# Next layer's first loads requested in the expert loop, PE turning each normalised tile at once, ACT scaling the rows

## The diff under test

`ring` and a semaphore now live for the whole kernel. `load_ahead` requests the parameters and the first two weight slots of a layer: layer 0's in setup, layer 1's in layer 0's expert loop after the store of expert 14, once expert 15's weights have been split; `ring` also serves as the experts' fourth weight slot. The constants are requested in setup after the second tile of `x` rather than after the fourth. PE transposes each tile of `h_tm` as soon as it is scaled, within setup and within both combines (also that of the last layer), and no longer in the mixers. In combine ACT scales the rows, in setup still DVE. In the mixers ACT splits the first weights before it rounds the banks.

```diff
+def load_ahead(sp, A, layer, par, ring, ahead_in):
+    sp.dma_start(par[:, :], A["params"][layer, :, :]).then_inc(ahead_in, 16)
+    for n in range(2):
+        width = P if SLOTS[n] in UNITS else 2 * P
+        sp.dma_start(ring[:, n, :, 0:width], A["w_in"][layer, n, :, :, 0:width]).then_inc(ahead_in, 16)
+
+def turn_rows(pe, tensor, scaler, bank, h_tm, ident):
+    for i in range(NT):
+        pe.wait_ge(scaler.done, scaler.at(f"h{i}"))
+        for k in range(KD):
+            m = pe.transpose(bank[k][:, i * P:(i + 1) * P], h_tm[:, i, k * P:(k + 1) * P], ident)
+        m.then_inc(tensor.done, tensor.step(f"turn{i}"))
...
 setup, sync:
                 for i in range(NT):
                     sp.dma_start(x_tm[:, i, :], A["x"][i * P:(i + 1) * P, :]).then_inc(x_in[i], 16)
-                sp.dma_start(const[:, :, :], A["const"]).then_inc(constants_in, 16)
+                    if i == 1:
+                        sp.dma_start(const[:, :, :], A["const"]).then_inc(constants_in, 16)
+                load_ahead(sp, A, 0, par, ring, ahead_in)
+            @block.tensor
+            def _(pe):
+                pe.wait_ge(constants_in, 16)
+                turn_rows(pe, tensor, vector, bank, h_tm, C["ident"])
...
 mixers, sync:
-                sp.dma_start(par[:, :], A["params"][bass.ds(layer, 1), :, :].rearrange("o p n -> (o p) n")).then_inc(par_in, 16)
-                for n in range(NSL + 2):
+                for n in range(2, NSL + 2):
...
 mixers, tensor:
                 def norm(_):
                     for k in range(KD):
-                        for i in range(NT):
-                            m = pe.transpose(bank[k][:, i * P:(i + 1) * P], h_tm[:, i, k * P:(k + 1) * P], C["ident"])
-                        m.then_inc(tensor.done, tensor.step(f"hT{k}"))
                         free[k] = vector, f"hT{k}"
...
 mixers, scalar:
                 def norm(_):
-                    act.wait_ge(par_in, 16)
+                    act.wait_ge(ahead_in, 48 * (layer + 1))
+                    hi(0, 0)
                     for k in range(KD):
-                        if k == KD // 2:
-                            hi(0, 0)
+                        if k == 2:
                             hi(0, 1)
-                        act.wait_ge(tensor.done, tensor.at(f"hT{k}"))
                         act_to(hT_hi[:, k, :], bank[k][:, :], ACT.Identity, f"hT{k}", scale=pcol("g_mix", k))
                     hi(1, 0)
                     hi(1, 1)
...
 moe:
-        w_gu = sb("w_gu", [P, GU_AHEAD, 2, 2048])
+        w_gu = sb("w_gu", [P, GU_AHEAD - 1, 2, 2048])
+        gu_at = [w_gu[:, slot, :, :] for slot in range(GU_AHEAD - 1)] + [ring[:, :, :, :].rearrange("p a k n -> p a (k n)")]
...
 experts, sync:
                     sp.dma_start(A["y"][e * CAP:(e + 1) * CAP, :], ye[:, e % 2, :]).then_inc(y_stored[e % 2], 16)
+                    if e == NE - 2 and layer + 1 < L:
+                        sp.wait_ge(vector.done, vector.at(f"w_lo1{NE - 1}"))
+                        load_ahead(sp, A, layer + 1, par, B["ring"], B["ahead_in"])
...
 combine:
+            @block.tensor
+            def _(pe):
+                turn_rows(pe, tensor, scalar, bank, h_tm, C["ident"])
...
 combine, vector:
                     if i:
-                        normalise(dve, scalar, vector, x_tm[:, i - 1, :], h_tm[:, i - 1, :], ms, i - 1)
-                normalise(dve, scalar, vector, x_tm[:, NT - 1, :], h_tm[:, NT - 1, :], ms, NT - 1)
+                        inverse(i - 1)
+                inverse(NT - 1)
...
 combine, scalar:
+                def scaled(i):
+                    act.wait_ge(vector.done, vector.at(f"r{i}"))
+                    act.activation(h_tm[:, i, :], x_tm[:, i, :], ACT.Copy, scale=ms[:, 2 * NT + i:2 * NT + i + 1]).then_inc(scalar.done, scalar.step(f"h{i}"))
+
                 for i in range(NT):
                     act.wait_ge(vector.done, vector.at(f"x{i}"))
                     root_mean_square(act, scalar, x_tm[:, i, :], h_tm[:, i, :], ms, eps, i)
+                    if i:
+                        scaled(i - 1)
+                scaled(NT - 1)
```

More of the change, by code:

```diff
@@ L181, in build @@
         h_tm = arena[:, 4096:8192].rearrange("p (i d) -> p i d", i=NT)
+        ring = sb(top, "ring", [P, 2, KD, 256])
+        ahead_in = top.enter_context(nc.semaphore("ahead_in"))
         ms = sb(top, "ms", [P, 3 * NT])
@@ L186, in pcol @@
             return par[:, PARAMS[name][0] + i:PARAMS[name][0] + i + 1]
-        setup(nc, A, known, seen, C, const, ident_bf, neg_bf, ccols, token_bf, order_bf, cos_t, sin_t, rows1, rows2, x_tm, h_tm, ms, eps)
+        setup(nc, A, known, seen, bank, par, ring, ahead_in, C, const, ident_bf, neg_bf, ccols, token_bf, order_bf, cos_t, sin_t, rows1, rows2, x_tm, h_tm, ms, eps)
         for layer in range(L):
             NAMED[0] = f"_{layer}"
-            mixers(nc, A, known, seen, layer, bank, C, ident_bf, neg_bf, cos_t, sin_t, rows1, rows2, par, pcol,
+            mixers(nc, A, known, seen, layer, bank, ring, ahead_in, C, ident_bf, neg_bf, cos_t, sin_t, rows1, rows2, par, pcol,
                    arena, x_tm, h_tm, ms, eps)
-            moe(nc, A, known, seen, layer, bank, C, ccols, token_bf, order_bf, par, pcol, x_tm, h_tm, ms, eps)
+            moe(nc, A, known, seen, layer, bank, ring, ahead_in, C, ccols, token_bf, order_bf, par, pcol, x_tm, h_tm, ms, eps)
         NAMED[0] = ""
@@ L231, in normalise, with setup @@
         dve.scalar_tensor_tensor(out, x, ms[:, 2 * NT + i:2 * NT + i + 1], gain, ALU.mult, ALU.mult).then_inc(vector.done, vector.step(f"h{i}"))
-def setup(nc, A, known, seen, C, const, ident_bf, neg_bf, ccols, token_bf, order_bf, cos_t, sin_t, rows1, rows2, x_tm, h_tm, ms, eps):
+def load_ahead(sp, A, layer, par, ring, ahead_in):
[9 more added lines that the diff above has]
+        m.then_inc(tensor.done, tensor.step(f"turn{i}"))
+def setup(nc, A, known, seen, bank, par, ring, ahead_in, C, const, ident_bf, neg_bf, ccols, token_bf, order_bf, cos_t, sin_t, rows1, rows2, x_tm, h_tm, ms, eps):
     with ExitStack() as ctx:
@@ L297, in setup, with mixers @@
         record(seen, steps)
-def mixers(nc, A, known, seen, layer, bank, C, ident_bf, neg_bf, cos_t, sin_t, rows1, rows2, par, pcol,
+def mixers(nc, A, known, seen, layer, bank, ring, ahead_in, C, ident_bf, neg_bf, cos_t, sin_t, rows1, rows2, par, pcol,
            arena, x_tm, h_tm, ms, eps):
@@ L308, in mixers @@
         sem = lambda n: ctx.enter_context(nc.semaphore(named(n)))
-        par_in, up_in, x_kept, x_again, spare_zeroed, gain_in = (sem(n) for n in ("par_in", "up_in", "x_kept", "x_again", "spare_zeroed", "gain_in"))
+        up_in, x_kept, x_again, spare_zeroed, gain_in = (sem(n) for n in ("up_in", "x_kept", "x_again", "spare_zeroed", "gain_in"))
         slot_in = [sem(f"slot_in{i}") for i in range(4)]
-        sems = [par_in, up_in, x_kept, x_again, spare_zeroed, gain_in, *slot_in]
-        ring = sb("ring", [P, 2, KD, 256])
+        sems = [up_in, x_kept, x_again, spare_zeroed, gain_in, *slot_in]
         HALF = [slice(0, KD // 2), slice(KD // 2, KD)]
@@ L359, in mixers @@
         w_out_at += [v_aug[:, :, :, :].rearrange("p i h d -> p (i h d)"), conv[:, 2:6, :].rearrange("p n t -> p (n t)")]
-        w_out_in = [(slot_in[(NSL + j) % 2], 16 * ((NSL + j) // 2 + 1)) for j in range(2)] + [(slot_in[2], 16), (slot_in[3], 16)]
+        w_out_in = [(slot_in[(NSL + j) % 2], 16 * ((NSL + j) // 2)) for j in range(2)] + [(slot_in[2], 16), (slot_in[3], 16)]
         out_hi, out_lo = (t[:, :, :].rearrange("p k t -> p (k t)").rearrange("p (k d) -> p k d", d=D) for t in (hT_hi, hT_lo))
@@ L395, in _ @@
                         sp.dma_start(spare, zeros[:, :].rearrange("p (o d) -> p o d", o=1).to_broadcast([P, 2 * SPARE, 512])).then_inc(spare_zeroed, 16)
-                    if n >= 2:
-                        sp.wait_ge(gpsimd.done, gpsimd.at(f"lo{last_unit(n - 2)}/1"))
+                    sp.wait_ge(gpsimd.done, gpsimd.at(f"lo{last_unit(n - 2)}/1"))
                     if n < NSL:
@@ L688, in hi @@
                     slot = SLOTS.index(UNITS[n].rstrip("01"))
-                    act.wait_ge(slot_in[slot % 2], 16 * (slot // 2 + 1))
+                    if slot >= 2:
+                        act.wait_ge(slot_in[slot % 2], 16 * (slot // 2))
                     at = P if UNITS[n][-1] == "1" else 0
@@ L869, in norm @@
                 def norm(_):
-                    dve.wait_ge(par_in, 16)
+                    dve.wait_ge(ahead_in, 48 * (layer + 1))
                     for k in range(KD):
@@ L1110, in mixers, with moe @@
         record(seen, steps)
-def moe(nc, A, known, seen, layer, bank, C, ccols, token_bf, order_bf, par, pcol, x_tm, h_tm, ms, eps):
+def moe(nc, A, known, seen, layer, bank, ring, ahead_in, C, ccols, token_bf, order_bf, par, pcol, x_tm, h_tm, ms, eps):
     with ExitStack() as ctx:
@@ L1123, in moe @@
         w_lo = sb("gu_lo", [P, 2, 2048], F32R)
-        h2T = w_gu[:, GU_AHEAD - 1, :, :].rearrange("p a n -> p (a n)").rearrange("p (k t) -> p k t", k=KD)
```

(16 more changed lines are left out.)

## What the kernel has to compute

```python
def rms_norm(x, g):
    xf = x.astype(F32)
    y = xf * lax.rsqrt(jnp.mean(xf * xf, axis=-1, keepdims=True) + EPS)
    return (y * g.astype(F32)).astype(x.dtype)

def reference(x, positions, ...):
    cos, sin = rope_tables(positions)
    for l in range(DEPTH):
        h = rms_norm(x, norm_mix_g[l])
        proj = h @ w_in[l]
        ...
        x = x + jnp.concatenate([y_a, y_b, y_c, y_d], axis=-1) @ w_out[l]
        h2 = rms_norm(x, norm_ffn_g[l])
        x = x + hier_moe(h2, moe_w_group[l], moe_b_group[l], moe_w_router[l], moe_b_router[l],
                         moe_w_gate[l], moe_w_up[l], moe_w_down[l]).astype(x.dtype)
    return rms_norm(x, final_norm_g)
```

## The kernel as it stood

| what | value |
|---|---|
| median of three runs | 1181.3 us (1179.66 to 1181.9) |
| profiled execution, its own time | 1180.15 us |
| its span in the trace | 1178.4 us |
| PE busy | 1003.1 us (85%) |
| DVE, ACT, POOL busy | 642.8, 519.2, 246.7 us |
| mean granted TensorE clock | 0.943 |
| first projection's first matmul, layer 0 / layer 1 | 26.39 / 600.41 us |
| first `hT_hi` on ACT, layer 0 / layer 1 | 21.30 / 595.23 us |
| four `hT_hi` on ACT in layer 1 | 2.40 us |
| last expert's result stored: `ye` written, first gather of combine issued (layer 0) | 566.45, 572.24 us |
| load of the last gain issued; first output tile begun | 1166.91, 1170.23 us |

### One profiled run, no edit

The page is one execution under the profiler, slowest core; times in us unless marked ns, Lnnn a source line. Parts: engine busy times, 40 slices in busy tenths (PEclk is TensorE's granted clock), DMA queues, the critical chain, the costliest instruction groups (busy, mean ns, idle before and its releaser), DMA issues. The chain is left out here.

```text
span 1178.4 us, 12046 instructions
## 1 busy us (share of the span) xinstructions
PE 1003.1 (85%) x4288; PEld 686.3 (58%) x4289; DVE 642.8 (55%) x941; ACT 519.2 (44%) x886; POOL 246.7 (21%) x188
## 2 busy tenths in 40 slices
PE   2999999997897599999179999999879849999960
PEld 2787676554463466676067866764536526776630
DVE  5784244445322677776469723455361256777736
ACT  5545333635212366564264443345451125555622
POOL 1553213305000111110244331231230010111001
PEclk9999999999898799999689999999999978999985
DMA  5436102200305899994562711211030188999925
GB/s 194 165 98 259 36 19 72 107 1 1 125 1 197 341 351 409 416 415 192 179 221 77 263 72 36 72 36 72 1 125 1 47 332 330 394 413 418 361 80 216
DMA packets 45662, 210.42 MB, mean 179 GB/s; under 512 B 4256, under 2 KB 8608, under 8 KB 29216
## 3 DMA queue, kind: packets, MB, share of 16 engines
q1 hardware_dynamic: 38688, 184.45, 40.4%
q0 software_dynamic: 6912, 25.17, 5.8%
HBM read 171.85 MB, written 37.75 MB: 178 GB/s over the span
## 5 line engine op out<-in xcount | busy, mean ns | idle before, releaser
L1484 DVE TENSOR_TENSOR gu_lo<-w_gu,gu_hi 128x2048 fp32r<-128x2048 f32 x64 | 146.5, 2291 | 88.3 <-ACT gu_hi L1356 88.3
L1081 POOL TENSOR_TENSOR w_lo<-ring,w_hi 128x512 fp32r<-128x512 f32 x104 | 138.6, 1341 | 259.4 <-ACT w_hi L671 259.2
L425 PE MATMUL bank<-hT_hi,w_hi 128*128 128x512 f32 x416 | 175.4, 422 | 10.5 <-ACT conv L671 5.5
L425 PE MATMUL bank<-hT_lo,w_hi 128*128 128x512 f32 x416 | 163.8, 394 | 0.0
L425 PE MATMUL bank<-hT_hi,w_lo 128*128 128x512 f32 x416 | 163.6, 393 | 0.0
L1356 ACT ACTIVATE gu_hi<-w_gu 128x2048 fp32r<-128x2048 f32 x64 | 122.3, 1913 | 75.7 <-PE bank L1253 75.7
L1253 PE MATMUL bank<-w_down,hidT 128*128 128x512 f32 x256 | 115.4, 593 | 1.5 <-ACT hidT L1381 1.5
L1253 PE MATMUL bank<-gu_hi,xT_hi 128*128 128x512 f32 x256 | 105.6, 412 | 6.4 <-DVE xT_lo L1489 6.4
L1244 POOL DMA_INDIRECT xe<-h,idx x32 | 41.8, 1306 | 295.4 <-DVE ye L1551 213.5
L1253 PE MATMUL bank<-gu_hi,xT_lo 128*128 128x512 f32 x256 | 102.3, 400 | 0.0
L1253 PE MATMUL bank<-gu_lo,xT_hi 128*128 128x512 f32 x256 | 101.9, 398 | 0.0
(11 more groups left out here) (242 smaller groups left out, 1655.8 us busy)
## 6 DMA issues: line engine op xcount, KB each, us to landing
w_gu<-in_w_moe SPq DMA_DIRECT2D x64, 1024.0 KB, 11.3
w_down<-in_w_moe SPq DMA_DIRECT2D x32, 1024.0 KB, 7.4
ring<-in_w_in SPq DMA_DIRECT2D x24, 1024.0 KB, 4.9
y<-ye SPq DMA_DIRECT2D x32, 512.0 KB, 6.3
y<-zeros SPq DMA_DIRECT2D x2, 5120.0 KB, 19.9
residual<-arena SPq DMA_DIRECT2D x2, 2048.0 KB, 11.8
ring<-in_w_out SPq DMA_DIRECT2D x4, 1024.0 KB, 4.8
arena<-residual SPq DMA_DIRECT2D x2, 2048.0 KB, 8.0
```

The source lines that it names most:

```text
L425: return pe.matmul(out, lhsT, rhs, start=start, stop=stop, skip_group_check=True)
L1081: pool.tensor_tensor(w_lo[:, n % 2, HALF[part], :], ring[:, slot % 2, HALF[part], at:at + P], w_hi[:, n % 2, HALF[part], :].bitcast(F32), ...
L1484: tt(w_lo[:, part, :], w_gu[:, e % GU_AHEAD, part, :], w_hi[:, part, :].bitcast(F32), ALU.subtract).then_inc(vector.done, vector.step(f"w_ ...
```

## Expected

PE was taken as busy without a gap once projections run, so the second projection's start counts. Terms: -4.5 - 2.9 + 0.8 + 0.5 + 1.6 = -4.5 us, giving 1176.8 us, range 1174.0 to 1180.0.

## Timing with the edit

The edit hardly moved the run time (+0.47%).

The changed kernel takes 1185.9 us (median of 11 runs, 1184.03 to 1193.69) against 1181.25 us (11 runs, 1177.23 to 1185.41) of the kernel before: ratio 1.0047, 95% interval 1.0032 to 1.0063. It is slower, where 1176.8 us was forecast.

The account below looks back on a forecast made before the run.

Parts of the forecast that it names:

- layer 1, release to the end of the first projection: Layer 1's mixers after the barrier: second projection starts sooner without transposes or load ahead; 4.5 us less 0.8 for the clock.
- Layer 0's start: Setup still ends with the sines at 18.7; second projection starts at 27.3, about 7.9 us after the barrier: 4.5 us gained.
- Layer 1's transposes behind the last tile: Layer 0's combine into layer 1: eight transposes follow the last scaled tile before the barrier, 1.6 us with drain.
- ACT scaling the rows: Combine into layer 1: ACT becomes the last engine, ending near 592.9, where DVE ended before.
- The clock in layer 1's first projection: Layer 1: without dense transposes to raise the clock, the first projection starts slow, 0.8 us lost.
- The last store behind 1.5 MB of loads: End of layer 0's experts: the 1.5 MB requested ahead delay the last expert's store by about 0.5 us.
- The last combine: Last layer's combine: gets the same transposes for nothing, ahead of the gain's load, 1.6 us lost.
- The way to the other side: Both layers' first projections: PE keeps half clock, 4.8 us each less the 0.8 counted, giving 1185.5 us; slower given 0.06.

## Afterwards

### Why the prediction was wrong

The changed kernel took 1185.9 us against 1181.25 (ratio 1.0047, 1.0032 to 1.0063); 1176.8 us, 4.5 less, was forecast. The main cause is where PE's transposes went. In both combines the last 16 of 32 begin as the last tile is being scaled and run on behind it, ahead of the barrier and mostly at half clock: from the last scaled tile to the next block's release, its first instruction behind the barrier, 3.4 us instead of 0.7 in both combines of one trace, and 3.5 and 3.1 us in those of a second. That costs 5.4 us in the first trace and 5.1 in the second, more than the change gained ahead of both layers' first projections together (5.1 and 4.3). With layer 1's transposes put back into the mixers and none in either combine, and all else of the change left in, the kernel took 1179.41 us, ratio 0.9992 (0.9976 to 1.0008) to the kernel before, where the changed kernel had 1.0047 and, measured a second time, 1.0027 (1.0010 to 1.0043): the loss is gone.

The steps of the forecast beside two traces of the changed kernel (us against the kernel before, minus is gained):

| step | forecast | first trace | second |
|---|---|---|---|
| layer 0's start, with setup's end | -4.5 | -3.8 | -2.5 |
| last expert's result of layer 0 to the first gather | +0.5 | +2.1 | +2.4 |
| layer 0's combine, first gather to the mixers' release | +1.6 | +2.8 | +2.8 |
| layer 1, release to the end of the first projection | -3.7 | -1.4 | -1.7 |
| last combine | +1.6 | +2.9 | +2.5 |
| sum | -4.5 | +2.6 | +3.5 |

So the miss of 7.1 and 8.0 us has no single step: every one came out dearer than forecast, the two combines together by 2.4 and 2.2 us.

Step by step:

- **Layer 0's start, forecast 4.5 us gained.** The mechanism was right: the first matmul comes 2.8 us after the release instead of 7.0. That the transposes in setup hide under DVE's sines was right in three of seven traces only: in the other four they ended 0.1 to 0.9 us behind the sines, and the release followed them; in the first trace of the changed kernel it came at 19.77 us, 0.4 later than before. Release to ACT's copy of the first projection, which follows its last matmul, fell from 12.72 us to 8.58 in one trace, 4.1 gained; but to 10.16 in a second trace of the same kernel, 2.6 gained. The forecast had no term for the clock here. PE stands still for 3.5 to 4.3 us between its transposes in setup and the projection; in five of six traces with that pause the projection ran partly at half clock (7.4 to 8.6 us instead of 5.8).
- **Layer 1's transposes behind the last tile, forecast 1.6 us.** This is the step that failed with the largest cost, once in each combine: it measured 2.7 us. The forecast counted 8 transposes, the last tile's, at 0.16 us each. The row it came from, 32 in 5.00 us, was a mixture: the clock rose during it (mean 0.73 from 593.5 to 598.6). In combine the clock was at 0.50 and one transpose cost 0.23 us. And as ACT scales the third tile only after the fourth's square and root, both tiles arrive together: 16 transposes, 3.67 us, end 2.7 us behind the last scaled tile. Both parts were to be had from the profile: the forecast itself had the two tiles back to back on ACT, and a clock of 0.55.
- **ACT scaling the rows, forecast no gain.** Right: first gather to last scaled tile 20.63 us, 20.57 before. But it left both last tiles to be turned together. With DVE scaling again and the transposes kept in combine the tail was 2.66 us instead of 3.43.
- **The clock in layer 1's first projection, forecast 0.8 us lost.** It lost 2.7: 8.44 us from first matmul to ACT's copy, where it took 5.74 behind the dense block of transposes. The forecast had the mechanism, that the dense block of transposes used to raise the clock, but gave 0.8 us without a working and did not see the pause. In the changed kernel the clock is at 0.50 from combine on, until 5.3 us into the projection. With PE kept busy in combine by spare transposes the clock stood at 1.00 when combine ended, and the projection still took 8.50 us: the 3.54 us pause between had lowered the clock again. With 12 spare transposes in the pause itself it took 6.08 us. So what counts is that PE worked right up to the projection, which the removed block of transposes had seen to. Release to ACT's copy fell from 12.60 to 11.24 us, 1.4 gained, where the forecast's steps came to 4.5 less 0.8 for the clock; the other 0.4 us is the first matmul, which comes 2.8 us after the release and not 2.4.
- **The last store behind 1.5 MB of loads, forecast 0.5 us.** The mechanism was right and the size was off: from the last expert's written result to combine's first gather 7.94 us instead of 5.80. With the loads requested after that store it was 6.10, and in layer 1, which has no such loads, it was 5.7 before and after the change. The store's landing alone took 4.7 us behind the loads and 2.7 ahead of them, with the DMA engines at a share of 1.09 as the store was issued; before the change they stood idle just ahead of it. The Trainium skill, page "DMA: Bandwidth & Descriptors", section "Queues, rings and completion order", says that each DMA engine takes its descriptors in ring order; the traces agree in that the store landed behind the loads issued ahead of it.
- **The last combine, forecast 1.6 us lost for nothing.** It lost 2.9 (first gather to first output tile 27.57 us, 24.71 before), again by 16 transposes at 0.23 us; without them it took 24.78. In a second trace it lost 2.5.
- **The way to the other side** named PE's half clock through the first projection in both layers, and 1185.5 us. The time is near that, but largely by another way: the clock cost 2.7 us in layer 1 and none or 1.6 in layer 0's two traces, and the tails and the store 7.7 us. That the time came near is luck. Three of the forecast's sums are 0.1 us off (31.8, 595.1 and 1185.5 for 31.9, 595.2 and 1185.6), which changes nothing.

The stages that the change touches sum to +2.6 us in the first trace and +3.5 in the second, of spans that grew by 6.3 and 4.2. The rest, 3.6 and 0.7 us, lies in long stages with unchanged order, each of which scatters by 2.5 to 5.2 us between traces of all variants. That this rest has a cause in the change is neither shown nor excluded.

The Trainium skill, page "TensorE: Matmul & The Clock Gate", "Part 1: The HAM clock gate", states that the throttled clock is the default state and that activity releases it, and that the number of slow matmuls varies from run to run. The traces agree on both: 0.50 through combine's idle stretches, and 5.77 against 7.35 us for one projection of one kernel. "Part 4: PE-mode transpose" of the same page says that the full clock does not engage for transposes in that mode. Here the measurement differs and decides: with spare transposes as PE's only work from 571.75 to 583.29 us the granted clock was 0.74 over 572 to 580 us and 1.00 over 580 to 585. These are float32 transposes that the profile lists as matmuls; that they use the mode which the page means is not shown.

### What to carry to other kernels

Work taken off the start of a PE-bound stage may be what brought its clock up: ask what PE does in the last microseconds ahead of the stage, and price the stage's first matmuls at half rate if a pause like the one here (3.5 us) is left. Work moved under another engine's shadow is free only if it ends with that engine; count what remains behind the last producer, at the clock of that stage, before a barrier. Prefetches issued ahead of a small store that a barrier waits for can delay it, here by 1.8 us: issue the store first.

### What the runs showed of the hardware

- A 128x128 float32 transpose takes 0.23 us at half clock (16 in 3.67) and 0.13 at full (16 in 2.03).
- A pause of 3.54 us was followed by a projection at clock 0.50 although PE had been at 1.00 until the pause; after pauses of 3.54 to 4.31 us in layer 0 the clock stayed at 1.00 once and was lower in part of the projection five times. With 12 transposes in layer 1's pause the clock was full by the projection's third matmul.
- 84 transposes as PE's only work took 11.54 us, and the clock rose from 0.50 to 1.00 during them; after the wait of 2.80 us behind them it was at 0.50 again (587 to 589 us).
- A store of 512 KB landed in 4.7 us behind 1.5 MB of loads and in 2.7 us ahead of them.
- ACT needs 1.13 us to scale 128x1024 float32 by a column, DVE 0.75.
- One kernel's time ranged over 0.6% in 31 runs (1177.76 to 1184.9), so stages in a trace were the finer measure here; effects of 2 us on the total could hardly be told apart.
